# First tiles with weights in ring places, and ScalarE's high parts ahead of GELU in the up projection

## The chip, the cores and the metric

The kernel runs on one core of one Trainium2 chip. The metric is the device time of one execution in microseconds; of several runs the median counts. A profiled execution gives the times of single instructions.

## The reference

One layer of a diffusion backbone over 1024 latent tokens and 128 context tokens, model width 1024, float32: an adaLN-modulated mixer (pooling and mLSTM heads), a residual with layer norm, and then the part that the change touches, a gated ConvFFN of inner width 2816:

```python
def conv_ffn(h, rows, cols, w_up, w_dw, b_dw, w_down):
    up = h @ w_up
    a, g = jnp.split(up, 2, axis=-1)
    g = depthwise_conv_3x3(g, w_dw) + b_dw        # on the latent grid; context: one row
    return (jax.nn.gelu(g) * a) @ w_down
```

Every float32 matrix product is made as three products of a high part (rounded to fp32r) and a low part (the rest): high x high, high x low, low x high.

## The kernel before

The kernel is written by hand for the engines: each engine has its own list of instructions, run strictly in order, and semaphores are the only order between engines. TensorE (PE) multiplies, VectorE (DVE), ScalarE (ACT) and GpSimd (POOL) prepare operands and evacuate PSUM, SP issues the DMAs.

The up projection goes through 22 tiles of 128 inner columns. The first tile (`first_group`) and the second (`plain_tile`) are plain products: four weight blocks q = 0 to 3 of 128 x 512 (two for the gate g, two for the value a), 36 matmuls of 384 columns each per block. The other 20 tiles (5 rounds of 4) use a Strassen-like scheme (`seven`): seven products of half-size blocks, 24 matmuls of 288 columns each, in place of eight. They need sums of the token operand, formed once (`t_sum(q)`, tile `tf`, split into `thi` by ScalarE and `tlo`), and sums of the weights, formed for each tile (`s_sum`, tile `wsum`, by GpSimd). `PRODUCTS` lists the seven; those numbered 1, 2, 4 and 6 use the token sums.

For each product ScalarE makes the high part of the weight (`s_hi`, `next_hi`: a copy to fp32r), and GpSimd the low part (`s_low`: raw minus high). Weight parts lie in a ring of four places, `xslot(n)`, n counting the products on through the tiles; a high part may be written when the product four back is done.

In a tile ScalarE's list is: copies of finished products out of PSUM in turn with the high parts of products 4, 5, 6; then the copy of product 3 (`gs`), the high part of the next tile's product 0, GELU of the tile before (`gelu`, which waits for that tile's convolution), the next tile's high parts 1 and 2, `acc_init` (first convolution tap), the copy of `val`, high part 3. VectorE's list in a tile: the convolution of the tile before (`conv`, 8 latent steps and 2 context steps), one step of another matrix product (`ada3`, in the first four rounds), the `c22` add, `u_make` (GELU times value), `load_taps`, the `c12` add. GpSimd's: low parts 4, 5, 6; then in every second tile `t_parts` (four subtractions for the down projection's weights), in the others `t_low` (two); then sums and low parts 0 to 3 of the next tile (`ahead`). TensorE waits ahead of product 1 for the `c12` add of the tile before and ahead of product 6 for the `c22` add of its own tile.

In the plain tile before the change the four weight blocks used two places, `whi`/`wlo` 0 and 1, those of the first tile, through `plain_hi(n, free)` on ScalarE and `lo(n)` on GpSimd. `t_lo` for token sums 0 and 1 ran on GpSimd between them, for sums 3 and 2 on VectorE behind `u_make(0, 0)`.

Of the kernel before, what the change touches and what calls it, by code (L numbers as in the profile page):

```python
# [5 lines left out]
F32 = mybir.dt.float32  # L6
# [111 lines left out]
def layer(nc, x_prompt, x_sample, c, state_C, state_n, state_m, c_ctx, w_ada, b_ada, w_in, b_gates,  # L118
          w_qk_conv, hn_g, w_pool, pool_scale, w_out, ln1_g, ln1_b, w_up, w_dw, b_dw, w_down,
          ln2_g, ln2_b, inv_count, y_prompt, y_sample, new_C, new_n, new_m, scan_rows, gate_rows, pool_out, x1_rows, u_rows, t_rows):  # L120
    with ExitStack() as stack, nc.allow_non_contiguous_dma(reason="normaliser column of the state, stabiliser rows"):
# [201 lines left out]
        def xslot(n):  # L323

            slot = n % 4
            return (whi[:, slot, :], wlo[:, slot, :]) if slot < 2 else (xhi[:, slot - 2, :], xlo[:, slot - 2, :])

# [141 lines left out]
        def grp(g):  # L469
            return slice(g * GN, (g + 1) * GN)  # L470
# [181 lines left out]
        def raw_wait(eng, n):  # L652

            eng.wait_ge(raw_in[n % RAWN], 16 * (n // RAWN + 1))
# [7 lines left out]
        def _(sp):  # L662
# [187 lines left out]
            def load_st(n):  # L850
                for half in range(2):
                    sp.dma_start(st[:, 2 * half:2 * half + 2, :].rearrange("p a n -> p (a n)"),
                                 w_down[0, bass.ds(P * n + half * KF * P, P), :]).then_inc(st_in, 16)
# [40 lines left out]
            load_st(0)  # L894
            for blk in range(N_ADA3):
                with sp.Fori(2 * blk, 2 * blk + 2) as b:
                    for jj in range(N_BODY):
                        up_loads(b, jj, blk)
# [169 lines left out]
        def _(pe):  # L1068
# [429 lines left out]
            def plain_tile():  # L1498
                for q in range(4):
                    wait_lo(pe, U_UP + 4 + q)  # L1500
                    if q == 0:
                        pe.wait_ge(g_out, 1)
                    if q == 2:
                        pe.wait_ge(val_copied, V_0 + 1)
                    for g in range(NG):
                        for k in range(KT // 2):
                            kk = (q % 2) * KT // 2 + k
                            for a, b in ((whi, h2hi), (whi, h2lo), (wlo, h2hi)):
                                last = mm(ps[:, 3 * (q // 2) + g, 0:GN], a[:, q % 2, k * P:(k + 1) * P], b[:, kk, grp(g)],
                                          start=(kk == 0 and a is whi and b is h2hi), stop=(kk == KT - 1 and a is wlo))  # L1510
                    last.then_inc(pe_unit, 1)

            def seven(b, jj, aux=None):

                j, done = N_BODY * b, jj + 1
                for n, (bank, (b_hi, b_lo), _) in enumerate(PRODUCTS):
# [14 lines left out]
                    if n in (1, 2):  # L1531
                        pe.wait_ge(tlo_pool, L_0 + n)
                    elif n in (4, 6):
                        pe.wait_ge(tlo_dve, L_0 + 2)
# [104 lines left out]
        def _(act):  # L1639
# [295 lines left out]
            modulate2(NT - 1)  # L1935
# [19 lines left out]
            def plain_hi(n, free):  # L1955
                raw_wait(act, n)
                act.wait_ge(pe_unit, free)
                fn(whi[:, n % 2, :], raw[:, n % 4, :], ACT.Copy).then_inc(whi_ready, 1)
# [18 lines left out]
            def next_hi(b, jj, n):  # L1977
                if jj < N_BODY - 1:
                    s_hi(b, jj + 1, n)
                else:  # L1980
                    s_hi(b + 1, 0, n)
# [62 lines left out]
            def seven(b, jj, end=False, aux=None, split=False):  # L2044
# [4 lines left out]
                fn(ps[:, PB:PB + 2, 0:TC], ps[:, PA:PA + 2, 0:TC], ACT.Copy).then_inc(x1_copied, 1)  # L2049
                s_hi(b, jj, 4)  # L2050
# [14 lines left out]
                if end:  # L2065
                    both_hi(D_U1, 0)
                else:
                    next_hi(b, jj, 0)
                gelu(j + (N_PLAIN + jj - 1))
                if end:  # L2070
                    both_hi(D_U1, 1)
                else:
                    next_hi(b, jj, 1)
                    next_hi(b, jj, 2)
# [12 lines left out]

            act.wait_ge(pe_unit, U_UP + 2)
# [3 lines left out]
            plain_hi(U_UP + 4, U_UP + 2)  # L2092
            plain_hi(U_UP + 5, U_UP + 2)
# [4 lines left out]
            plain_hi(U_UP + 6, U_UP + 5)  # L2098
            t_hi(3)
            plain_hi(U_UP + 7, U_UP + 6)  # L2100
# [3 lines left out]
            s_hi(0, 0, 0)  # L2104
            gelu(0)
            act.wait_ge(pe_unit, U_S)
            s_hi(0, 0, 1)
# [3 lines left out]
            t_hi(2)  # L2111
            act.wait_ge(g_out, 2)
            acc_init(1, 1)
            with act.Fori(0, BODIES - 1) as b:
                for jj in range(N_BODY):
                    seven(b, jj, split=jj % 2 == 1)
# [45 lines left out]
        def _(pool):  # L2162
# [180 lines left out]
            def t_lo(q):  # L2343
                pool.wait_ge(thi_ready, T_0 + T_ORDER.index(q) + 1)
                if q < 2:
                    pool.wait_ge(t_ready, T_0 + q + 2)
                sub_hi(tlo[:, q, :, :], tf[:, q, :, :], thi[:, q, :, :]).then_inc(tlo_pool, 1)
# [81 lines left out]
            lo(U_UP + 4)  # L2429
            lo(U_UP + 5)  # L2430
            t_lo(0)
            lo(U_UP + 6)
            lo(U_UP + 7)
            t_lo(1)
# [33 lines left out]
        def _(dve):  # L2468
# [562 lines left out]
            dve.wait_ge(h2lo_ready, NT)  # L3031
            t_sum(0)
            t_sum(1)
            t_sum(3)
            conv(0, 0)
            t_sum(2)
            u_make(0, 0)
            load_taps(1)
            for q in (3, 2):
                dve.wait_ge(thi_ready, T_0 + T_ORDER.index(q) + 1)  # L3040
                tt(tlo[:, q, :, :], tf[:, q, :, :], thi[:, q, :, :].bitcast(F32), ALU.subtract).then_inc(tlo_dve, 1)
# [246 lines left out]
```

## Time and profile before

| | us |
|---|---|
| runs of the kernel, median (lowest to highest of 3) | 1379.21 (1375.27 to 1379.88) |
| the profiled execution, own time | 1377.72 |
| its span, first to last instruction | 1376.0 |
| TensorE busy | 1274.1 |
| VectorE busy | 1028.5 |
| GpSimd busy | 677.1 |
| ScalarE busy | 589.6 |

The profiled execution lies within the runs. Busy times are sums over the span; engines overlap, so what a stage costs is read from the engine that ends last in it. The up projection's tiles lie between about 590 and 1115 us.

### The profile page before, as it was taken

The page shows a single profiled execution, that of the slowest core. Times are in us where ns is not written, and L with a number is a line of the kernel's source. Part 1 is how long each engine was busy: PE and PEld are TensorE (multiplying, and loading weights), DVE is VectorE, ACT ScalarE, POOL GpSimd, SP SyncE. Part 2 cuts the span into 40 slices and gives each one's busy share as a digit, 9 for nine tenths or more (in the row PEclk, how much of TensorE's full clock was granted, in tenths as well). Part 3 has the DMA queues.
Part 4 walks back from the last instruction along what each step waited for, and adds up shares of the span by engine and source line. Part 5 has one row for each costly group of instructions (what it writes and reads, how often), then busy time and mean ns, then how long its engine had stood idle before and what let it go on. Part 6 is the DMA issues. An engine that isn't in the chain of part 4 may idle for free.

```text
span 1376.0 us, 21762 instructions
## 1 busy us (share of the span) xinstructions
PE 1274.1 (93%) x7739; PEld 1178.0 (86%) x7739; DVE 1028.5 (75%) x1510; ACT 589.6 (43%) x1019; POOL 677.1 (49%) x507
## 2 busy tenths in 40 slices
PE   5899899988999699998799999999999999999994
PEld 3689899878988577898799999999999988888883
DVE  7565749674567688879978778877884789888688
ACT  5442123343435735444344444444453455445430
POOL 1001999333334131228869787888777874200001
PEclk9899999998999899999899999999999999999998
DMA  9433231363325253111353454436453579946691
GB/s 342 143 93 85 65 87 51 101 213 92 102 85 182 94 185 107 62 62 31 119 171 135 155 174 145 158 130 201 139 172 111 187 248 349 351 125 220 231 336 77
DMA packets 164339, 210.28 MB, mean 153 GB/s; under 512 B 10567, under 2 KB 101795, under 8 KB 164003
## 3 DMA queue, kind: packets, MB, share of 16 engines
q1 hardware_dynamic: 163774, 204.47, 45.3%
q0 software_dynamic: 288, 4.72, 0.9%
q8 instruction: 46, 0.75, 0.2%
q14 instruction: 34, 0.28, 0.1%
q10 hardware_dynamic: 197, 0.06, 0.0%
HBM read 161.49 MB, written 47.72 MB: 152 GB/s over the span
## 4 chain that ended last, share of the span: by engine, by line
PE 71%; DVE 13%; issue 4%; POOL 4%; DMA 4%; ACT 3%; SPq 0%; DVEq 0%; POOLq 0%; ACTq 0%
PE ps L1545 10%; PE ps L1543 10%; PE ps L1544 10%; PE ps L1199 10%; PE ps L1576 5%; PE ps L1578 5%; PE ps L1577 5%; DVE qk L2665 2%; DVE aacc L2683 2%; PE ps L1151 2%; DMA adaw<-in_w_ada 1%; PE ps L1110 1%; PE ps L1419 1%; PE ps L1421 1%; PE ps L1420 1%
## 5 line engine op out<-in xcount | busy, mean ns | idle before, releaser
L2977 DVE SCALAR_TENSOR_TENSOR ps<-gs,taps,ps 128x945 f32<-128x945 f32 (+2 forms) x176 | 215.9, 1226 | 56.8 <-ACT ps L1953 51.3
L1199 PE MATMUL ps<-h1hi,whi 128*128 128x384 f32 x432 | 155.1, 359 | 0.0
L1199 PE MATMUL ps<-h1lo,whi 128*128 128x384 f32 x432 | 147.6, 342 | 0.0
L1199 PE MATMUL ps<-h1hi,wlo 128*128 128x384 f32 x432 | 147.5, 341 | 0.0
L2318 POOL TENSOR_TENSOR rstd<-mv,neghalf 128x1 f32<-128x1 f32 x27 | 27.5, 1017 | 243.5 <-DVE mv L3151 165.7
L1576 PE MATMUL ps<-dwhi,uhi 128*128 128x512 f32 x290 | 113.0, 390 | 1.3 <-POOL dwlo L2170 1.3
L1578 PE MATMUL ps<-dwhi,ulo 128*128 128x512 f32 x290 | 112.8, 389 | 0.0
L1577 PE MATMUL ps<-dwlo,uhi 128*128 128x512 f32 x290 | 112.8, 389 | 0.0
L1543 PE MATMUL ps<-thi,xhi 128*128 128x288 f32 x320 | 95.4, 298 | 4.1 <-issue 4.1
L2170 POOL TENSOR_TENSOR wlo<-raw,whi 128x512 fp32r<-128x512 f32 x46 | 69.8, 1518 | 59.4 <-ACT whi L1648 29.1
L1543 PE MATMUL ps<-thi,whi 128*128 128x288 f32 x320 | 94.2, 294 | 2.0 <-POOL wlo L2170 2.0
L1545 PE MATMUL ps<-thi,xlo 128*128 128x288 f32 x320 | 95.3, 298 | 0.0
L1544 PE MATMUL ps<-tlo,xhi 128*128 128x288 f32 x320 | 95.2, 297 | 0.0
L1545 PE MATMUL ps<-thi,wlo 128*128 128x288 f32 x320 | 94.4, 295 | 0.0
L1544 PE MATMUL ps<-tlo,whi 128*128 128x288 f32 x320 | 94.2, 294 | 0.0
L2683 DVE SCALAR_TENSOR_TENSOR aacc<-adaw,colv,aacc 128x512 f32<-128x512 f32 x84 | 85.3, 1055 | 2.3 <-DMA adaw<-in_w_ada 1.5
L1199 PEld LDWEIGHTS ps<-h1hi,whi 128*128 128x128 f32 x432 | 83.4, 193 | 2.0 <-issue 0.2
L1199 PEld LDWEIGHTS ps<-h1lo,whi 128*128 128x128 f32 x432 | 83.5, 193 | 1.8 <-issue 0.3
L1199 PEld LDWEIGHTS ps<-h1hi,wlo 128*128 128x128 f32 x432 | 83.4, 193 | 0.0
L1648 ACT ACTIVATE whi<-raw 128x512 fp32r<-128x512 f32 x42 | 26.2, 627 | 132.5 <-PE ps L1199 131.5
L1543 PE MATMUL ps<-h2hi,xhi 128*128 128x288 f32 x240 | 71.4, 298 | 2.8 <-POOL xlo L2170 2.8
L1545 PE MATMUL ps<-h2hi,wlo 128*128 128x288 f32 x240 | 71.5, 298 | 0.0
(425 smaller groups left out, 3999.3 us busy)
## 6 DMA issues: line engine op xcount, KB each, us to landing
raw<-in_w_up SPq DMA_DIRECT2D x78, 256.0 KB, 4.5
u_rows<-val SPq DMA_DIRECT2D x22, 576.0 KB, 2.9
adaw<-in_w_ada SPq DMA_DIRECT2D x24, 512.0 KB, 4.0
st<-in_w_down SPq DMA_DIRECT2D x22, 512.0 KB, 4.3
t_rows<-st SPq DMA_DIRECT2D x11, 1024.0 KB, 5.0
raw<-in_w_in SPq DMA_DIRECT2D x40, 256.0 KB, 4.2
w_raw<-in_w_down SPq DMA_DIRECT2D x33, 256.0 KB, 5.0
v_raw<-u_rows SPq DMA_DIRECT2D x33, 256.0 KB, 4.7
```

Source lines behind the costliest of these rows:

```text
L1151: last = mm(ps[:, 3 * tile + g, 0:GN], a[:, n % 2, k * P:(k + 1) * P], b[:, kk, grp(g)], start=(kk == 0 and a is whi and b is h1hi), stop= ...
L1199: last = mm(ps[:, bank, 0:GN], a[:, n % 2, k * P:(k + 1) * P], b[:, kk, grp(g)], start=(kk == 0 and a is whi and b is h1hi), stop=(kk == K ...
L1543: mm(out, hi_w[:, ks], b_hi[:, k, cols], start=(n < 2 and k == 0), stop=False, skip_group_check=True)
L1544: mm(out, hi_w[:, ks], b_lo[:, k, cols], start=False, stop=False, skip_group_check=True)
L1545: last = mm(out, lo_w[:, ks], b_hi[:, k, cols], start=False, stop=(k == KH - 1), skip_group_check=True)
L1576: mm(out, u_hi, w_hi, start=start, stop=False, skip_group_check=True)
L1577: mm(out, u_hi, w_lo, start=False, stop=False, skip_group_check=True)
L1578: return mm(out, u_lo, w_hi, start=False, stop=stop, skip_group_check=True)
L2170: return nc.gpsimd.tensor_tensor(out, full, hi_part.bitcast(F32), ALU.subtract)
L2665: last = stt(dst[:, o], src[:, i_], w[a], dst[:, o], ALU.mult, ALU.add)
L2683: last = stt(out, src, s_col, out, ALU.mult, ALU.add)
L2977: step(stt(a3[:, ro, co], g3[:, ri, ci], taps[:, tap:tap + 1], a3[:, ro, co], ALU.mult, ALU.add), 2 + m)
```

## The change

Four things are done.

- The plain tile's weight blocks take the ring places 2, 3, 1 and 2 (`plain_slot`), and their high parts 0 and 1 are made ahead of the last `modulate2`. GpSimd makes all four low parts (`plain_lo`) in one row.
- All four `t_lo` are on VectorE, `t_lo(0)` ahead of the first convolution, `t_lo(1)`, `t_sum(2)`, `t_lo(2)` and `t_lo(3)` behind `u_make(0, 0)`; `t_sum(3)` follows the first convolution. ScalarE's `t_hi(3)` is later, and `t_hi(2)` stands in the first seven-product tile, behind its first copy.
- SP waits for all four token sums ahead of the loads of the seven-product loop.
- In every tile but the last, ScalarE makes the high parts of the next tile's products 1 and 2 ahead of GELU.

```diff
+        def plain_slot(q):
+
+            return xslot((2, 3, 1, 2)[q])
...
             load_st(0)
+            sp.wait_ge(t_ready, T_0 + 4)
...
                     if q == 2:
                         pe.wait_ge(val_copied, V_0 + 1)
+                    hi_w, lo_w = plain_slot(q)
                     for g in range(NG):
                         for k in range(KT // 2):
                             kk = (q % 2) * KT // 2 + k
-                            for a, b in ((whi, h2hi), (whi, h2lo), (wlo, h2hi)):
-                                last = mm(ps[:, 3 * (q // 2) + g, 0:GN], a[:, q % 2, k * P:(k + 1) * P], b[:, kk, grp(g)],
-                                          start=(kk == 0 and a is whi and b is h2hi), stop=(kk == KT - 1 and a is wlo))
+                            for n, (a, b) in enumerate(((hi_w, h2hi), (hi_w, h2lo), (lo_w, h2hi))):
+                                last = mm(ps[:, 3 * (q // 2) + g, 0:GN], a[:, k * P:(k + 1) * P], b[:, kk, grp(g)],
+                                          start=(kk == 0 and n == 0), stop=(kk == KT - 1 and n == 2))
...
-                    if n in (1, 2):
-                        pe.wait_ge(tlo_pool, L_0 + n)
-                    elif n in (4, 6):
-                        pe.wait_ge(tlo_dve, L_0 + 2)
+                    if n in (1, 2, 4, 6):
+                        pe.wait_ge(tlo_dve, L_0 + (1, 2, 4, 6).index(n) + 1)
...
                 modulate2(t - 1)
                 norm2(t)
-            modulate2(NT - 1)
...
-            def plain_hi(n, free):
-                raw_wait(act, n)
+            def plain_hi(q, free):
+                raw_wait(act, U_UP + 4 + q)
                 act.wait_ge(pe_unit, free)
-                fn(whi[:, n % 2, :], raw[:, n % 4, :], ACT.Copy).then_inc(whi_ready, 1)
+                fn(plain_slot(q)[0], raw[:, q, :], ACT.Copy).then_inc(whi_ready, 1)
...
                 fn(ps[:, PB:PB + 2, 0:TC], ps[:, PA:PA + 2, 0:TC], ACT.Copy).then_inc(x1_copied, 1)
+                if first_tile:
+                    t_hi(2)
                 s_hi(b, jj, 4)
...
                     next_hi(b, jj, 0)
+                    next_hi(b, jj, 1)
+                    next_hi(b, jj, 2)
                 gelu(j + (N_PLAIN + jj - 1))
                 if end:
                     both_hi(D_U1, 1)
-                else:
-                    next_hi(b, jj, 1)
-                    next_hi(b, jj, 2)
...
+            plain_hi(0, U_UP)
+            plain_hi(1, U_UP)
+            modulate2(NT - 1)
             act.wait_ge(pe_unit, U_UP + 2)
             fn(wide(gs[:, 0, :]), ps[:, 0:3, 0:GN], ACT.Copy).then_inc(g_out, 1)
             act.wait_ge(g_out, 1)
             acc_init(0, 0)
-            plain_hi(U_UP + 4, U_UP + 2)
-            plain_hi(U_UP + 5, U_UP + 2)
+            plain_hi(2, U_UP + 2)
             act.wait_ge(pe_unit, U_UP + 4)
             fn(wide(val[:, 0, :]), ps[:, 3:6, 0:GN], ACT.Copy).then_inc(val_copied, 1)
             t_hi(0)
             t_hi(1)
-            plain_hi(U_UP + 6, U_UP + 5)
-            t_hi(3)
-            plain_hi(U_UP + 7, U_UP + 6)
+            plain_hi(3, U_UP + 5)
+            s_hi(0, 0, 0)
+            gelu(0)
             act.wait_ge(pe_unit, U_UP + 6)
             fn(wide(gs[:, 1, :]), ps[:, 0:3, 0:GN], ACT.Copy).then_inc(g_out, 1)
             act.wait_ge(pe_unit, U_S - 1)
-            s_hi(0, 0, 0)
-            gelu(0)
+            s_hi(0, 0, 1)
+            t_hi(3)
+            act.wait_ge(g_out, 2)
+            acc_init(1, 1)
             act.wait_ge(pe_unit, U_S)
-            s_hi(0, 0, 1)
             fn(wide(val[:, 1, :]), ps[:, 3:6, 0:GN], ACT.Copy).then_inc(val_copied, 1)
             for n in range(2, 4):
                 s_hi(0, 0, n)
-            t_hi(2)
-            act.wait_ge(g_out, 2)
-            acc_init(1, 1)
-            with act.Fori(0, BODIES - 1) as b:
+            for jj in range(N_BODY):
+                seven(0, jj, split=jj % 2 == 1, first_tile=jj == 0)
+            with act.Fori(1, BODIES - 1) as b:
...
-            def t_lo(q):
-                pool.wait_ge(thi_ready, T_0 + T_ORDER.index(q) + 1)
-                if q < 2:
-                    pool.wait_ge(t_ready, T_0 + q + 2)
-                sub_hi(tlo[:, q, :, :], tf[:, q, :, :], thi[:, q, :, :]).then_inc(tlo_pool, 1)
+            def plain_lo(q):
+                pool.wait_ge(whi_ready, U_UP + 4 + q + 1)
+                hi_w, lo_w = plain_slot(q)
+                sub_hi(lo_w, raw[:, q, :], hi_w).then_inc(wlo_pool, 1)
...
-            lo(U_UP + 4)
-            lo(U_UP + 5)
-            t_lo(0)
-            lo(U_UP + 6)
-            lo(U_UP + 7)
-            t_lo(1)
+            for q in range(4):
+                plain_lo(q)
             ahead(0, 0)
...
             dve.wait_ge(h2lo_ready, NT)
+
+            def t_lo(q, formed):
+
+                dve.wait_ge(thi_ready, T_0 + T_ORDER.index(q) + 1)
+                dve.wait_ge(t_ready, T_0 + formed)
+                tt(tlo[:, q, :, :], tf[:, q, :, :], thi[:, q, :, :].bitcast(F32), ALU.subtract).then_inc(tlo_dve, 1)
+
             t_sum(0)
             t_sum(1)
+            t_lo(0, 2)
+            conv(0, 0)
             t_sum(3)
-            conv(0, 0)
-            t_sum(2)
             u_make(0, 0)
             load_taps(1)
-            for q in (3, 2):
-                dve.wait_ge(thi_ready, T_0 + T_ORDER.index(q) + 1)
-                tt(tlo[:, q, :, :], tf[:, q, :, :], thi[:, q, :, :].bitcast(F32), ALU.subtract).then_inc(tlo_dve, 1)
+            t_lo(1, 3)
+            t_sum(2)
+            t_lo(2, 4)
+            t_lo(3, 3)
             dve.wait_ge(pe_unit, U_S)
```

## Rows read from the trace of the kernel before

**Rows 1.** Stretches: length, busy PE, PEld, DVE, ACT, POOL, PE clock, DMA share, GB/s
```profile
609.90:681.60 71.70, 58.00 (x337) 56.64 (x337) 70.53 (x47) 29.66 (x35) 56.61 (x25) 0.91 0.18 56
687.00:1030.00 343.00, 343.00 (x2591) 343.00 (x2590) 268.95 (x308) 157.37 (x262) 280.58 (x212) 1.00 0.47 158
```

**Rows 2.** Timeline of TensorE in the head: start, duration, instruction, idle before
```profile
636.08 0.69 PE L1509 MATMUL ps<-h2hi,whi 128*128 128x384 f32 x1 [4.35 <-POOL wlo L2170]
...
656.79 0.37 PE L1543 MATMUL ps<-thi,whi 128*128 128x288 f32 x1 [2.05 <-POOL wlo L2170]
...
666.28 0.61 PE L1543 MATMUL ps<-h2hi,xhi 128*128 128x288 f32 x1 [2.78 <-POOL xlo L2170]
...
681.57 0.58 PE L1543 MATMUL ps<-thi,xhi 128*128 128x288 f32 x1 [4.10 <-issue]
```

**Rows 3.** Timeline of VectorE in the head
```profile
609.87 2.55 DVE L2940 TENSOR_TENSOR tf<-h2hi 128x2304 f32<-128x2304 f32 x1
...
617.63 3.68 DVE L2945 TENSOR_TENSOR tf<-h2hi,tf 128x2304 f32<-128x2304 f32 x1
...
627.50 7.39 DVE L2954 TENSOR_TENSOR tf<-tf,h2lo 128x2304 f32<-128x2304 f32 x1
634.82 10.05 DVE L2977 SCALAR_TENSOR_TENSOR ps<-gs,taps,ps 128x945 f32<-128x945 f32 x8
...
655.35 1.35 DVE L2995 TENSOR_TENSOR val<-acc_ctx,val 128x128 f32<-128x128 f32 x1
...
657.90 7.20 DVE L3041 TENSOR_TENSOR tlo<-tf,thi 128x2304 fp32r<-128x2304 f32 x2
...
667.19 9.98 DVE L2977 SCALAR_TENSOR_TENSOR ps<-gs,taps,ps 128x945 f32<-128x945 f32 x8
...
680.72 0.75 DVE L3023 TENSOR_TENSOR val<-val,ps 128x576 f32<-128x576 f32 x1
```

**Rows 4.** Timeline of GpSimd in the head
```profile
625.02 7.46 POOL L2170 TENSOR_TENSOR tlo<-tf,thi 128x2304 fp32r<-128x2304 f32 x1 [2.56 <-DVE tf L2946]
...
638.89 5.14 POOL L2170 TENSOR_TENSOR tlo<-tf,thi 128x2304 fp32r<-128x2304 f32 x1
```

**Rows 5.** Timeline of ScalarE in the head
```profile
604.56 2.90 ACT L1918 ACTIVATE h2f<-ps,adaT,ada1p 128x128 f32<-128x128 f32 x8 [1.53 <-PE ps L1409]
...
655.46 2.13 ACT L1962 ACTIVATE thi<-tf 128x2304 fp32r<-128x2304 f32 x1 [1.17 <-DVE tf L2950]
```

**Rows 6.** Timeline of ScalarE in one tile of the loop
```profile
719.00 0.65 ACT L2058 ACTIVATE x<-ps 128x576 f32<-128x576 f32 x1 [1.93 <-PE ps L1545]
...
723.25 0.39 ACT L1946 ACTIVATE acc_ctx<-acc_ctx,taps 128x128 f32<-128x128 f32 x1
723.54 1.07 ACT L1947 ACTIVATE ps<-ps,taps 128x1024 f32<-128x1024 f32 x1
...
731.47 0.63 ACT L1972 ACTIVATE xhi<-wsum 128x512 fp32r<-128x512 f32 x1 [1.86 <-POOL wsum L2379]
...
734.98 0.64 ACT L2049 ACTIVATE ps<-ps 128x576 f32<-128x576 f32 x1 [0.49 <-PE ps L1545]
```

**Rows 7.** Timeline of GpSimd in the same tile
```profile
730.07 1.29 POOL L2379 TENSOR_TENSOR wsum<-wsum,raw 128x512 f32<-128x512 f32 x1
```

**Rows 8.** Timeline of VectorE in the same tile
```profile
722.88 0.15 DVE L3002 COPY cpair<-colv 128x1 f32 x1 [3.38 <-DMA adaw<-in_w_ada]
...
726.99 0.71 DVE L2995 TENSOR_TENSOR val<-acc_ctx,val 128x128 f32<-128x128 f32 x1
...
728.90 0.74 DVE L3028 TENSOR_TENSOR gs<-x,ps 128x576 f32<-128x576 f32 x1
733.43 10.06 DVE L2977 SCALAR_TENSOR_TENSOR ps<-gs,taps,ps 128x945 f32<-128x945 f32 x8 [3.79 <-ACT ps L1953]
...
748.65 0.74 DVE L3023 TENSOR_TENSOR val<-val,ps 128x576 f32<-128x576 f32 x1
```

**Rows 9.** Timeline of ScalarE in the last round
```profile
1069.73 0.63 ACT L1972 ACTIVATE whi<-wsum 128x512 fp32r<-128x512 f32 x1 [1.87 <-POOL wsum L2379]
...
1073.89 0.64 ACT L2049 ACTIVATE ps<-ps 128x576 f32<-128x576 f32 x1 [1.14 <-PE ps L1545]
```

More of the change, by code:

```diff
@@ L2042, in t_split, with seven @@
                 fn(st_r[:, 3, :], st[:, 2, :], ACT.Copy).then_inc(st_step, 1)
-            def seven(b, jj, end=False, aux=None, split=False):
+            def seven(b, jj, end=False, aux=None, split=False, first_tile=False):
                 j, par = N_BODY * b, jj % 2
```

## The prediction

> **What bounds the kernel now.** I read the table of stretches first [rows 1]. From 687 to 1030 us TensorE is busy 343.00 of 343.00 us at full clock: the up projection's loop is bound by TensorE, and no tile of it can become shorter by work done earlier elsewhere. Ahead of it, from 609.9 to 681.6 us, TensorE is busy 58.00 of 71.7 us, while VectorE is busy 70.53 of them. So the stretch to look at is the head, and its engine is VectorE.
>
> TensorE's own idle times [rows 2] show where the head ends. It waits for GpSimd's low parts (4.35, 2.05 and 2.78 us), but the last and longest wait, up to 681.57, is put down to nothing. The code names it: product 6 of the first seven-product tile waits for `c22_added`, and VectorE's add L3023 runs from 680.72 to 681.47 [rows 3]. That add stands behind the whole of VectorE's list: `t_sum`, the first convolution, `u_make`, two `t_lo`, the memsets, the second convolution. Whatever TensorE gains before it is spent waiting there.
>
> **How VectorE and GpSimd share time.** A `t_sum` step of 2304 columns takes 2.55 us alone [rows 3]. Beside GpSimd's `t_lo` (7.46 us, 5.14 when only the convolution is beside it) the same form takes 7.39 [rows 3, 4]: the one that starts second ends when the first has finished, plus its own time. Beside a weight-sized GpSimd subtraction it takes 3.68, that is 1.13 more. The convolution's 8 steps, whose accumulator lies in PSUM, take 10.05 with GpSimd busy beside them. So each pair of SBUF-only instructions that meets costs VectorE about 1.1.
>
> **The change, first the head.** *Ring places.* The four plain weight blocks get places that are free earlier, and `plain_hi(0)` and `plain_hi(1)` run before the last `modulate2`. ScalarE waited 1.53 us there for the transposes [rows 5]; two high parts take 2 x 0.55 = 1.1 (the loop's high part: 0.63, the next instruction 0.55 after its start [rows 6]). They fit; if that cover were missing, h2 and VectorE's whole list would be 1.1 later. The plain tile then loses its waits and ends about 8 us earlier, which is worth nothing: product 6 of the next tile still waits for VectorE. GpSimd can't spoil this: the last high part it needs, for product 6, follows `t_hi(2)` and two copies on ScalarE, near 663, and three low parts of 1.3 with their meetings end by 669, over 10 us ahead of that wait.
>
> *The low parts of T.* All four `t_lo` are now on VectorE, two of them new there. I add up VectorE's list from 609.87 [rows 3]: 10 `t_sum` steps and 4 low parts at 2.55 are 35.7; the first convolution 10.05 and an estimated 0.9 for its two context taps, 11.0; `u_make` and the taps 2.55 (655.35 to 657.90); the memsets 2.1 (657.90 + 7.20 to 667.19); the second convolution up to the end of the add 14.3 (667.19 to 681.47). That is 65.65. To it come meetings with GpSimd: of its some eight weight-sized instructions I find four beside SBUF-only work beyond the one already inside `u_make`, 4 x 1.13 = 4.5. `t_lo(2)` now waits for ScalarE's `t_hi(2)`, which stands after the copy of product 0 and cannot start before `t_sum(2)` ends: one thi copy, 2.1 [rows 5]. Five hand-overs at an estimated 0.1 are 0.5. Sum 72.75, against 71.6 before: the head ends **1.2 later**. Bounds: no meeting, no wait, 65.65, that is 6 earlier; eight meetings and the 1.1 above, 6 later. I take the middle, since meetings are what rows 3 show whenever both engines have SBUF-only work.
>
> Here stands a rule of the Trainium skill, GPSIMD Engine Reference, § 4.1 Engine selection: elementwise work with two inputs belongs on VectorE, being some two times slower on GpSimd. The rows agree on the price, 5.14 against 2.55 [rows 3, 4]. By the rule the move of two low parts saves 2 x 2.6 = 5.2 us of engine time; by the list above it adds 5.1 to the engine that is last.
>
> *SP's new wait* for `t_ready` holds the loads of the next tile, the `adaw2` load and the store of the next u row. `t_sum(2)` now ends near 658 by my list, and the store and the weight loads ahead of this wait are issued after `u_make`, which is over by 646. Before, `u_make` ended later than that (655.35 plus 2.4), so these loads go out no later than they did: nothing.
>
> **The change, the loop.** This is in every tile. GELU now stands behind `next_hi(1)` and `next_hi(2)`. The latter needs GpSimd's second weight sum and product 5 of the running tile. Behind GELU stand, in order: `u_make`, the taps and the `c12` add on VectorE, for which TensorE's product 1 of the next tile waits, and ScalarE's `acc_init`, for which the next convolution waits.
>
> Leg A. In a tile where GpSimd also forms the four down-projection parts (every second one) the high part of product 2 starts at 731.47, released by GpSimd's sum [rows 6, 7]. GELU ran at 723.25, 8 us ahead of it. GpSimd's chain starts from TensorE's product 2 (copy at 719.00) and moves with TensorE, so 731.47 stays. Then: high part 0.55, GELU 1.36 (723.25 to 724.61), start of `u_make` to end of `c12` 2.65 (726.99 to 728.90 + 0.74 [rows 8]), signals 0.1: 736.13. Product 0 of the next tile was done at 734.95 [rows 6]. TensorE stands **1.2 us**. Before, `c12` ended at 729.64, 5.3 ahead of that.
>
> Leg B. `acc_init` before stood only behind the high part; 731.47 + 0.55 to 733.43 gives it 1.4 [rows 6, 8]. Now it follows `c12`: the convolution starts at 736.13 + 0.05 + 1.4 = 737.6 instead of 733.43, 4.15 later. From there to the end of the `c22` add it took 15.95 (733.43 to 748.65 + 0.74 [rows 8]), ada3 and its meetings with GpSimd inside. So `c22` ends at 753.55. Product 6 is due five products after 734.95; five products are 719.00 to 734.98, 15.98, so at 750.95, and with leg A at 752.15. TensorE stands another **1.4 us**. Bounds: 0, if the meetings in ada3 vanish in the new alignment, and 3.0, if the two aacc steps wait once more each.
>
> Leg C. A later `u_make` holds SP's store of u, then the store of the parts, then the loads, `adaw2` last; VectorE waited 3.38 us for `adaw2` in such a tile [rows 8]. Between 0 and 1.6 per pair; I take 0, because TensorE's stalls of legs A and B move everything else by as much.
>
> In the tiles without the four parts the second sum comes about when product 5 ends, and the same chain gives `c12` over 1 us ahead of product 1: no stall.
>
> Pairs: rows like 731.47 recur seven times in the four rounds with ada3 (731.47, 776.01 and so on to 998). The first pair is free, as TensorE is late there anyhow. 7 x (1.2 + 1.4) = 18.2. The last round has no ada3; there the high part starts at 1069.73 and product 0 is done at 1073.85 [rows 9], the chain of 4.66 ends at 1074.4: 0.5, twice, 1.0.
>
> Sum: 1.2 + 18.2 + 1.0 = 20.4. The profiled execution took 1377.72 us (1.7 around its span of 1376.0), within 0.1% of the median of three, 1379.21. 1377.72 + 20.4 = **1398**.
>
> **Rivals.** *Only leg A.* The convolution and ada3 meet GpSimd less and `c22` stays ahead: 1.2 + 7 x 1.2 + 1.0 = 10.6, so 1388. For it: without any meeting ada3's pair took 1.4 less in the head. Against: GpSimd is busy 280.58 of 343 us [rows 1].
>
> *Faster: the head pays.* VectorE without GpSimd's 5 to 7 us instructions beside it: its list ends up to 6 earlier, at 675.6, and TensorE starts product 6 then; if GELU's delay also stays under cover, 1372. It decides where the loop costs less than 0.7 a pair. For it: the largest meeting (7.39) does go away. The rule of the Trainium skill quoted above (GPSIMD Engine Reference, § 4.1) points to this side too. Against: leg A is a plain chain of measured durations, and nothing in it shrinks because the head is shorter.
>
> *No change that can be told.* The head gains its 6 and leg A alone is paid, 9.4: 1381.
>
> *Worse: the clock.* A TensorE stall of 2.05 us left the next matmul at 0.37 us; after one of 2.78 the same form takes 0.61, after 4.10 it takes 0.58 [rows 2]: the engine had stood still and came back at the lower level, 1.2 GHz. The granted clock of 0.91 over 71.7 us [rows 1] is 6.5 us lost, about 2.1 for each of the three longer stalls. If leg B reaches 2.8 by its upper bound, each pair costs 1.4 + 2.1 more: 7 x 3.5 = 24.5, so 1422.
>
> **Numbers.** Both legs 0.55, leg A alone 0.18, the clock 0.07, no change 0.09, faster 0.11. A measurement of this kernel tells 0.3%, some 4 us, from nothing. Slower 0.80, same 0.09, faster 0.11. The range leaves out the faster case, half of "no change" and half of the clock case: 1382 to 1412. The likeliest case alone: 1390 to 1408.
>
> **What would show it.** In the profile after: product 6 of the first seven-product tile starts near 682.7, with a long TensorE idle in front. In the loop TensorE is no longer 100% busy; it waits some 1.2 us ahead of product 1 of every second tile, and about as long ahead of product 6 of the same tile; GELU starts right after the second high part. The forecast is wrong if the loop shows no TensorE idle, or if VectorE's `c22` add in the head ends well before 680.

## The result: slower by 1.9%

| | before | after |
|---|---|---|
| median of the runs | 1379.55 us (4 runs) | 1405.6 us (4 runs, 1402.03 to 1406.78) |
| profiled execution, own time | 1377.72 us | 1406.78 us |
| its span | 1376.0 us | 1405.1 us |

The ratio of the times is 1.0194, 95% interval 1.0175 to 1.0213. The forecast was 1398 with a range of 1382 to 1412. The sign came, and 26 us instead of 20; two of the forecast's three legs came as described, the third was taken as nothing and is the largest.

The table of stretches of the changed kernel answers to [rows 1] (columns as there); its stretches are the head and the loop:

```profile
609.90:683.00 73.10, 54.88 (x333) 53.77 (x333) 69.67 (x52) 28.40 (x33) 43.00 (x24) 0.89 0.15 48
689.00:1050.00 361.00, 341.89 (x2539) 338.24 (x2538) 270.34 (x299) 153.50 (x257) 278.60 (x210) 1.00 0.45 142
```

TensorE, which had no idle time in the loop before, now stands 19.1 us of 361 there. In the head GpSimd is relieved of 13.6 us and the stretch is no shorter.

**The head.** TensorE's timeline shows two long waits in place of the four of [rows 2] (and one of 1.10): one for a low part of GpSimd, and the last, longest one, which ends at the same add of VectorE:

```profile
656.35 0.40 PE L1547 MATMUL ps<-h2hi,xhi 128*128 128x288 f32 x1 [3.52 <-POOL xlo L2176]
...
681.58 0.58 PE L1547 MATMUL ps<-thi,xhi 128*128 128x288 f32 x1 [13.45 <-issue]
```

VectorE's list answers to [rows 3]:

```profile
608.06 2.55 DVE L2941 TENSOR_TENSOR tf<-h2hi 128x2304 f32<-128x2304 f32 x1
...
648.06 3.54 DVE L2950 TENSOR_TENSOR tf<-tf,h2lo 128x2304 f32<-128x2304 f32 x1
...
657.35 6.12 DVE L3038 TENSOR_TENSOR tlo<-tf,thi 128x2304 fp32r<-128x2304 f32 x2 [2.19 <-ACT thi L1965]
...
675.57 1.91 DVE L2983 SCALAR_TENSOR_TENSOR acc_ctx<-gs,taps,acc_ctx 128x127 f32<-128x127 f32 x2
...
677.63 3.18 DVE L3008 SCALAR_TENSOR_TENSOR aacc<-adaw,cpair,aacc 128x512 f32<-128x512 f32 x2
680.74 0.74 DVE L3024 TENSOR_TENSOR val<-val,ps 128x576 f32<-128x576 f32 x1
```

From 608.06, where `t_sum` starts, to 681.58 it is 73.52 us, against 71.70 before: 1.8 longer. Experiment 1 shows what these 1.8 are made of.

**The loop.** TensorE's timeline; its idle times between 690 and 1130 us that are longer than 0.2 us, but for seven that repeat those of 834.65 and 852.06:

```profile
731.95 0.50 PE L1547 MATMUL ps<-thi,whi 128*128 128x288 f32 x1 [2.88 <-issue]
...
780.54 0.37 PE L1547 MATMUL ps<-thi,xhi 128*128 128x288 f32 x1 [2.11 <-issue]
...
834.65 0.37 PE L1547 MATMUL ps<-thi,xhi 128*128 128x288 f32 x1 [1.10 <-DVE gs L3029]
...
852.06 0.37 PE L1547 MATMUL ps<-thi,xhi 128*128 128x288 f32 x1 [1.28 <-issue]
...
882.24 0.40 PE L1547 MATMUL ps<-thi,whi 128*128 128x288 f32 x1 [0.90 <-DVE gs L3029]
...
971.57 0.37 PE L1547 MATMUL ps<-thi,xhi 128*128 128x288 f32 x1 [1.54 <-issue]
...
1075.08 0.40 PE L1547 MATMUL ps<-h2hi,xhi 128*128 128x288 f32 x1 [1.20 <-DVE adaT L3064]
...
1101.44 0.37 PE L1547 MATMUL ps<-thi,xhi 128*128 128x288 f32 x1 [0.66 <-DVE gs L3029]
...
1122.36 0.40 PE L1547 MATMUL ps<-h2hi,whi 128*128 128x288 f32 x1 [1.49 <-ACT growT L2125]
```

Four places are to be told apart. Product 1 of every second tile, released by VectorE's `c12` add (`gs`): leg A of the forecast, four times 0.9 to 1.1. Product 6 of the same tile, 17.4 us later: leg B, six times 1.27 to 1.29. Product 6 of the tiles between (2.88, 2.11, 1.54, and four of 0.16 to 0.18): this is leg C, which the forecast took as nothing. And three waits in the last round.

A wait delays by more than its idle time: matmuls follow each other every 0.13 us but last 0.29, and the first one after a wait is followed 0.21 later, so 0.16 + 0.08 = 0.24 comes on top. After the wait of 2.88 the matmuls last 0.44 and follow each other every 0.24, until 735.4: from 732 to 756 us the granted clock is 0.93, 1.7 us lost.

One pair of tiles shows the mechanism. ScalarE, answering to [rows 6]: GELU (L1949, L1950) stands behind the high part that GpSimd's sum releases.

```profile
877.72 0.63 ACT L1975 ACTIVATE whi<-wsum 128x512 fp32r<-128x512 f32 x1 [1.86 <-POOL wsum L2384]
878.25 0.39 ACT L1949 ACTIVATE acc_ctx<-acc_ctx,taps 128x128 f32<-128x128 f32 x1
878.54 1.06 ACT L1950 ACTIVATE ps<-ps,taps 128x1024 f32<-128x1024 f32 x1
```

GpSimd in the same tile, answering to [rows 7]:

```profile
876.32 1.28 POOL L2384 TENSOR_TENSOR wsum<-wsum,raw 128x512 f32<-128x512 f32 x1
```

VectorE, answering to [rows 8]: it stands 5.10 us for GELU, and TensorE's product 1 starts at 882.24, when the add of 881.44 ends.

```profile
879.73 0.52 DVE L2996 TENSOR_TENSOR val<-acc_ctx,val 128x128 f32<-128x128 f32 x1 [5.10 <-ACT ps L1950]
...
881.44 0.74 DVE L3029 TENSOR_TENSOR gs<-x,ps 128x576 f32<-128x576 f32 x1
883.80 10.06 DVE L2978 SCALAR_TENSOR_TENSOR ps<-gs,taps,ps 128x945 f32<-128x945 f32 x8 [1.61 <-ACT ps L1956]
893.89 1.65 DVE L2983 SCALAR_TENSOR_TENSOR acc_ctx<-gs,taps,acc_ctx 128x127 f32<-128x127 f32 x2
...
898.87 0.74 DVE L3024 TENSOR_TENSOR val<-val,ps 128x576 f32<-128x576 f32 x1
```

From the end of GpSimd's sum, 877.60, to product 1 it is 4.64 us (4.82 in the tile of 834.65); the forecast's chain made 4.77 of it (731.36 to 736.13). From the convolution's start to the end of the `c22` add it is 15.81 us, and product 6 starts 0.10 later.

Leg C is read from SP's queue (issue time, time to issue, line, transfer), here ahead of the wait that ends at 780.54:

```profile
760.28 0.37 SPq L852 DMA_DIRECT2D u_rows<-val  x1
760.91 0.41 SPq L865 DMA_DIRECT2D t_rows<-st_r  x1
766.08 1.20 SPq L856 DMA_DIRECT2D st<-in_w_down  x2
...
770.52 1.45 SPq L881 DMA_DIRECT2D adaw<-in_w_ada  x1
```

The store of u waits for `u_make`. Behind it the load of `st` waits 5.2 us until the parts' store is complete, and the weights and `adaw2` stand behind that load. Before, the load of `st` waited as long behind the parts' store (751.97 to 757.12), but the store of u in front of them came 8.9 us earlier:

```profile
751.34 0.37 SPq L848 DMA_DIRECT2D u_rows<-val  x1
...
757.12 1.20 SPq L852 DMA_DIRECT2D st<-in_w_down  x2
```

In the changed kernel VectorE then waits for `adaw`, and its `c22` add ends at 780.44:

```profile
776.14 0.15 DVE L3003 COPY cpair<-colv 128x1 f32 x1 [1.19 <-DMA adaw<-in_w_ada]
...
776.46 3.31 DVE L3008 SCALAR_TENSOR_TENSOR aacc<-adaw,cpair,aacc 128x512 f32<-128x512 f32 x2
779.70 0.74 DVE L3024 TENSOR_TENSOR val<-val,ps 128x576 f32<-128x576 f32 x1
```

The first matmul of the down projection comes at 1115.3 us before and 1144.7 after. The stretch from `t_sum`'s start to it, called the up stretch below, is 505.4 us before and 536.7 after; what follows it is unchanged (260.7 and 260.4).

### The profile page after: what moved, and what is told of

Its sections match the earlier page's. It is cut to its first block, busy times and chain, and to the rows that moved or that the text cites. A ratio compares the mean times of both kernels' runs of the same rounds, so it can differ in the third digit from the quotient of the medians.

```text
span 1405.1 us, 21709 instructions
## 1 busy us (share of the span) xinstructions
PE 1280.0 (91%) x7739; PEld 1179.4 (84%) x7739; DVE 1041.4 (74%) x1512; ACT 589.0 (42%) x1019; POOL 663.7 (47%) x505
## 4 chain that ended last, share of the span: by engine, by line
PE 44%; POOL 19%; issue 14%; DVE 14%; DMA 4%; ACT 4%; POOLq 0%; SPq 0%; DVEq 0%; ACTq 0%
PE ps L1204 10%; POOL wsum L2384 6%; PE ps L1580 5%; PE ps L1582 5%; PE ps L1581 5%; POOL wlo L2176 4%; POOL xlo L2176 3%; DVE qk L2666 2%; DVE aacc L2684 2%; PE ps L1156 2%; PE ps L1547 2%; PE ps L1549 2%; PE ps L1548 2%; DMA adaw<-in_w_ada 1%; PE ps L1424 1%
## 5 line engine op out<-in xcount | busy, mean ns | idle before, releaser
L2176 POOL TENSOR_TENSOR wlo<-raw,whi 128x512 fp32r<-128x512 f32 x43 | 58.5, 1361 | 72.8 <-ACT whi L1975 32.5
L1547 PEld LDWEIGHTS ps<-thi,xhi 128*128 128x128 f32 x320 | 61.1, 191 | 27.7 <-issue 23.8
```

Of the source, the lines that this page charges most:

```text
L1547: mm(out, hi_w[:, ks], b_hi[:, k, cols], start=(n < 2 and k == 0), stop=False, skip_group_check=True)
L2176: return nc.gpsimd.tensor_tensor(out, full, hi_part.bitcast(F32), ALU.subtract)
```

## The experiments

Theory G: the place of GELU in ScalarE's list is the whole loss, and the changed head is about neutral. Rival H: the head, or lateness that it hands on through VectorE and SP, is the loss. Rival K: VectorE and GpSimd collide more in the new alignment.

**1. GELU alone put back**, in the changed kernel (`e1_gelu_first`):

```diff
                     next_hi(b, jj, 0)
-                    next_hi(b, jj, 1)
-                    next_hi(b, jj, 2)
                 gelu(j + (N_PLAIN + jj - 1))
                 if end:
                     both_hi(D_U1, 1)
+                else:
+                    next_hi(b, jj, 1)
+                    next_hi(b, jj, 2)
```

> The changed kernel with GELU back in its old place: behind the high part of product 0, ahead of those of products 1 and 2. Everything in the head stays changed. Theory G (the loss is GELU's place in ScalarE's list; the head alone costs its 1.8 us from the last h2 low part to product 6 of the first seven-product tile): 1379 to 1383 us, no TensorE idle in the loop after that product. Rival H (the two low parts moved to VectorE and SP's wait put VectorE and the loads late, and the loop never makes it up): 1400 or more, with the idle ahead of products 1 and 6 still there. Rival K (the earlier high parts let GpSimd's low parts fall beside VectorE's SBUF-only work): 1379 to 1383 as well.

Measured: 1378.34 us, ratio 0.999 (0.9971 to 1.001); up stretch 504.2. The stretch of [rows 1] is full again:

```profile
687.00:1030.00 343.00, 343.00 (x2585) 342.62 (x2585) 272.23 (x306) 157.81 (x263) 282.12 (x213) 1.00 0.47 158
```

H falls: the head stays changed here and costs nothing that can be told. In this profile it is even shorter than before. From `t_sum`'s start at 613.34 to product 6 it is 70.67 us, and 70.67 in experiment 10 too, against 71.70 before and 73.52 in the changed kernel:

```profile
684.01 0.58 PE L1547 MATMUL ps<-thi,xhi 128*128 128x288 f32 x1 [10.20 <-issue]
```

Up to the context steps behind the second convolution VectorE's list has the same times as in the changed kernel, to 0.02 us. Then these steps take 0.74 instead of 1.91 and ada3's 1.41 instead of 3.18:

```profile
680.84 0.74 DVE L2984 SCALAR_TENSOR_TENSOR acc_ctx<-gs,taps,acc_ctx 128x127 f32<-128x127 f32 x2
...
681.83 1.41 DVE L3009 SCALAR_TENSOR_TENSOR aacc<-adaw,cpair,aacc 128x512 f32<-128x512 f32 x2
```

GpSimd stands idle beside them, since the high part of product 1 comes behind GELU:

```profile
683.61 1.27 POOL L2177 TENSOR_TENSOR wlo<-wsum,whi 128x512 fp32r<-128x512 f32 x1 [3.47 <-ACT whi L1975]
```

In the changed kernel the high part is earlier, and GpSimd works without a break from 670 to 680 us. So GELU's place costs 2.85 us in the head as well, by meetings of VectorE and GpSimd, as rival K says.

**2. GELU alone moved**, in the kernel before (`e2_order_only`): the same lines the other way round, as in the change, and nothing else of it.

> The kernel before with the order of ScalarE's list alone changed: high parts 1 and 2 of the next tile ahead of GELU, head untouched. Theory G: nearly the whole loss, 1402 to 1407 us, with TensorE idle of about 1.1 us ahead of product 1 or product 6 of the even tiles' successors and 1.3 ahead of product 6 of the odd tiles. Rival H: 1378 to 1383. Rival K: 1402 to 1407 too.

Measured: 1408.68 us, a little above G's 1402 to 1407; ratio 1.0216 (1.018 to 1.0252); up stretch 535.1, with the same waits:

```profile
807.80 0.37 PE L1543 MATMUL ps<-thi,whi 128*128 128x288 f32 x1 [1.27 <-issue]
...
838.18 0.37 PE L1543 MATMUL ps<-thi,xhi 128*128 128x288 f32 x1 [1.11 <-DVE gs L3027]
```

The head is 74.43 us here, 2.7 longer than before. One edit makes the whole loss, and undoing it removes it.

**3. GELU between the two high parts** (`e3_gelu_mid`):

```diff
                     next_hi(b, jj, 1)
-                    next_hi(b, jj, 2)
                 gelu(j + (N_PLAIN + jj - 1))
...
+                else:
+                    next_hi(b, jj, 2)
```

> The changed kernel with GELU between the high parts of products 1 and 2. The first is released by GpSimd's first sum, 2.5 us ahead of the second sum, so GELU starts 2.5 to 3 us earlier than in the changed kernel, and the c12 add with it. Theory G: leg A (1.1 us to spare by 1.4 then) is gone, leg B (1.3) shrinks to 0 to 0.3 a pair: 1380 to 1386 us. Rival K: GpSimd's low part of product 1 is as early as in the changed kernel, so at least half of the loss stays: 1390 to 1400. Rival H: 1400 or more.

Measured: 1386.78 us, 0.8 above G's range and below K's; ratio 1.0057 (1.0038 to 1.0077); up stretch 516.8. One idle time per pair is left, ahead of product 6 of the odd tiles:

```profile
843.75 0.37 PE L1547 MATMUL ps<-thi,xhi 128*128 128x288 f32 x1 [1.27 <-issue]
```

Of the 26 us, 19 hang on the high part of product 2 alone, the one that waits for GpSimd's second sum. Leg A and leg C are gone. Leg B stands as before, although the expectation had it at 0 to 0.3. VectorE's timeline ahead of that wait:

```profile
826.88 10.06 DVE L2979 SCALAR_TENSOR_TENSOR ps<-gs,taps,ps 128x945 f32<-128x945 f32 x8 [1.61 <-ACT ps L1956]
836.98 2.59 DVE L2984 SCALAR_TENSOR_TENSOR acc_ctx<-gs,taps,acc_ctx 128x127 f32<-128x127 f32 x2
...
842.90 0.74 DVE L3025 TENSOR_TENSOR val<-val,ps 128x576 f32<-128x576 f32 x1
```

The convolution starts 0.47 us after product 1 (826.41), in the changed kernel 1.56 after it. But it takes 16.76 to the end of the `c22` add instead of 15.81, most of that in the two context steps, 2.59 against 1.65. What the earlier start gives, these take. GpSimd's two subtractions into `st_r` run beside them here (835.47 to 838.13); in the changed kernel those end at 894.10, as the context steps begin.

**4. GpSimd's second sum earlier** (`e4_parts_late`): GELU behind both high parts, but GpSimd forms the down projection's parts behind the second sum instead of ahead of the sums.

```diff
-            def ahead(b, jj):
+            def ahead(b, jj, between=None):
...
+                    if n == 1 and between is not None:
+                        between()
```

> The changed kernel with GELU left behind both high parts, but GpSimd's parts for the down projection (four or two subtractions) moved from ahead of the next tile's first sum to behind its second. Theory G with the chain through GpSimd: the second high part is then released by product 5 and no longer by the second sum, 2.9 us earlier in the tiles with four parts. Leg A vanishes, leg B nearly: 1381 to 1390 us. If what releases the second high part is not the cause, and the loss hangs on how the two engines collide (K) or on the head (H): 1400 or more. A third way: the parts end later, their store and the loads queued behind it on SP are later, and the adaw2 wait ahead of c22 grows: 1390 to 1400.

Measured: 1403.7 us, ratio 1.0151 (1.0107 to 1.0195). G's number missed: 1403.7 lies in the range given for K and H, and the trace shows the third way of the expectation. Legs A and B are gone, as they should be, but the wait ahead of product 6 of the even tiles is now in every pair, 1.65 to 3.24 long:

```profile
830.88 0.37 PE L1547 MATMUL ps<-thi,whi 128*128 128x288 f32 x1 [1.83 <-issue]
```

Ahead of it VectorE waits for `adaw2`:

```profile
826.69 0.15 DVE L3004 COPY cpair<-colv 128x1 f32 x1 [3.11 <-DMA adaw<-in_w_ada]
```

SP had issued it late, behind the load of `st` that is issued 5.9 us after the parts' store:

```profile
811.12 0.41 SPq L865 DMA_DIRECT2D t_rows<-st_r  x1
817.01 0.91 SPq L856 DMA_DIRECT2D st<-in_w_down  x2
...
820.67 1.39 SPq L881 DMA_DIRECT2D adaw<-in_w_ada  x1
```

The profiled execution is the slowest of four (1392.92 to 1410.97). In five places behind these waits and the `adaT` one, 11 to 13 matmuls follow each other every 0.24 us instead of 0.13, some 6.7 us in all.

**5. The same, with SP's load of `st` behind the loads of the weights and `adaw2`** (`e5_parts_late_loads`):

```diff
+                if (jj % 2 == 0) if blk is not None else (jj == 0):
+                    sp.wait_ge(st_out, 64 * b + (SI_0 + 32 * (jj // 2)))
+                    load_st(2 * b + jj // 2)
...
-                    sp.wait_ge(st_out, 64 * b + (SI_0 + 32 * (jj // 2 + 1)))
-                    load_st(2 * b + (jj // 2 + 1))
```

> The kernel with GpSimd's parts late (GELU still behind both high parts), and one thing more: SP's load of the next st block, which waits for the store of the parts, stands behind the next tile's weight loads and adaw2 load, no longer ahead of them. Theory G with leg C (the late u_make holds the store, the store holds the st load, and that held the weights and adaw2, so c22 of the even tiles was late by 1.7 to 3.2 us): legs A and B are already gone in that kernel, leg C goes now: 1380 to 1387 us, no idle ahead of product 6 of the even tiles. If the late parts themselves or collisions on the SBUF side are the cause: 1398 to 1406, as without this edit.

Measured: 1381.48 us, ratio 1.0015 (0.9997 to 1.0033). The loop has no idle time; one of the last round's three is left:

```profile
1055.31 0.40 PE L1547 MATMUL ps<-h2hi,xhi 128*128 128x288 f32 x1 [1.21 <-DVE adaT L3065]
```

With the second sum and the loads out of the way GELU may stand behind both high parts. The two chains together are the loop's whole loss.

**6. Less ada3** (`e6_ada3_one_column`), in the changed kernel:

```diff
-                    out = aacc2[blk][w][:, :]
-                    last = stt(out, adaw2[:, :], cpair[:, w:w + 1], out, ALU.mult, ALU.add)
+                    out = aacc2[blk][w][:, 0:1]
+                    last = stt(out, adaw2[:, 0:1], cpair[:, w:w + 1], out, ALU.mult, ALU.add)
```

> The changed kernel with the two accumulation steps of ada3 cut to one column of 512 each (511 columns of that product are left out; waits, copies and loads stay). Theory G: what is behind the convolution on VectorE gets 1.3 to 3.2 us shorter, so leg B (ahead of product 6 of the odd tiles) vanishes and leg C loses most; leg A stays and shows in every pair, 7 x 1.2, and the last round's 3.8 stays: 1390 to 1396 us. If the idle ahead of product 6 had another cause than the VectorE list behind the convolution: 1400 to 1406.

Measured: 1395.06 us, ratio 1.012 (1.0081 to 1.0159). The number came, its parts did not: leg A shows once, not in every pair, and the waits ahead of product 6 shrink to 0.3 in one tile and 0.55 in the other without going:

```profile
739.19 0.37 PE L1547 MATMUL ps<-thi,xhi 128*128 128x288 f32 x1 [2.37 <-DVE gs L3029]
```

The legs do not look like independent terms: a wait at product 6 of one tile leaves less of the one at the next product 1. It fits that in the changed kernel leg A is absent in the pairs in which leg C is long.

**7. A shorter head** (`e7_early_add`): experiment 1, and the `c22` add of the first seven-product tile ahead of the second convolution instead of behind it; VectorE's first two rounds are unrolled for that, and product 4 waits for all four `t_lo`.

```diff
             t_lo(1, 3)
             t_sum(2)
-            t_lo(2, 4)
             t_lo(3, 3)
+            t_lo(2, 4)
...
+                if early:
+                    c22_add()
```

> A version that could beat both: the changed kernel with GELU in its old place, t_lo(3) ahead of t_lo(2) on VectorE, and in the first seven-product tile alone the c22 add ahead of the second convolution. If the head is bound by VectorE's list through that add, as said: product 6 starts near the end of product 5 and no longer behind the convolution, 12 us earlier; then product 1 of the next tile waits for the c12 add, which is still behind the convolution, about 5 us earlier than now. 1372 to 1376 us. If the time saved is given back at the next c22 add: 1377 to 1380.

Measured: 1375.38 us, ratio 0.997 (0.9954 to 0.9986), the fastest of all and within the 1372 to 1376 expected; up stretch 501.9, 2.3 less than in experiment 1. The add (started at 669.10) no longer sets the head's end, and the next wait of the list takes most of the gain:

```profile
684.70 0.61 PE L1547 MATMUL ps<-thi,whi 128*128 128x288 f32 x1 [5.36 <-DVE gs L3037]
```

**8. The loads moved, GELU and GpSimd's parts left as in the change** (`e8_late_gelu_early_loads`): the lines of experiment 5 on the changed kernel.

> The changed kernel (GELU behind both high parts, the four down-projection parts where they were), with one thing added: SP loads the next raw down-projection weights behind the next tile's weight and adaw2 loads instead of ahead of them. Theory G in its present form: the wait ahead of product 6 of even tiles (up to 2.9 us, leg C) came through SP's queue and goes away; leg A (about 1.1 recorded, ahead of product 1, released by VectorE's gs) then shows in every pair, and leg B (1.28 ahead of product 6 of odd tiles) stays. Seven pairs of some 2.7, 19, the last round 3.8, against the 1378.3 of the kernel with GELU ahead: 1397 to 1403. Rival S: SP's order is the whole loss, also of legs A and B, because everything that is late in the tile is late through a DMA: 1382 to 1388. Rival K (VectorE and GpSimd collide more, the loads have no part in it): as the changed kernel, 1404 to 1408.

Measured: 1418.49 us, ratio 1.0294 (1.0271 to 1.0317): all three theories missed. GpSimd forms the parts ahead of its sums here, and now it waits for the late `st`:

```profile
828.97 1.29 POOL L2406 TENSOR_TENSOR st<-st 128x512 f32<-128x512 f32 x1 [1.50 <-DMA st<-in_w_down]
...
837.13 1.29 POOL L2384 TENSOR_TENSOR wsum<-wsum,raw 128x512 f32<-128x512 f32 x1
```

Its second sum is later by that, and TensorE's product 1 with it:

```profile
843.25 0.37 PE L1547 MATMUL ps<-thi,xhi 128*128 128x288 f32 x1 [2.47 <-DVE gs L3029]
```

From the sum's end, 838.42, to product 1 it is 4.83 us, as in the changed kernel. So the run answers its question in a way it wasn't made for. VectorE's wait for `adaw2` is gone, leg C's cause with it, and leg A stands in every pair, twice as long (2.28 to 2.50), because the head of its chain was delayed. Ahead of other products TensorE waits 0.78 to 1.83 four times for GpSimd's low parts, and behind three of the long waits 13 or 14 matmuls run at half rate.

**9. The same with less ada3** (`e9_one_column_early_loads`): the lines of experiments 6 and 8.

> As the run before this one, and ada3's two accumulation steps of a tile take 1 of 512 columns (the other 511 are left out, so that this matrix product is not computed). Theory G: with 1.6 us less work on VectorE between the convolution and the c22 add, leg B (product 6 of odd tiles) goes, and leg A alone is left: 1.1 to 1.3 recorded ahead of product 1 in each of seven pairs, and 3.8 in the last round: 1389 to 1394. If leg A and leg B are one lateness that shows at whichever wait comes first (rival), a pair still costs 1.5 or more, and the time is 1394 or more. If the SP order was the whole loss of the run with one column alone (1395.1), 1380 to 1385.

Measured: 1417.86 us, ratio 1.0292 (1.0269 to 1.0315). It has experiment 8's fault, waits of 2.28 to 2.51 ahead of product 1 from the second pair on, so G's 1389 to 1394 missed and it gives no price for leg A alone. One thing it does show: with ada3 nearly gone leg B falls from 1.28 to 0.31.

**10. GELU late in the last round alone** (`e10_late_last_round`), in the changed kernel:

```diff
                     next_hi(b, jj, 0)
-                    next_hi(b, jj, 1)
-                    next_hi(b, jj, 2)
+                    if late:
+                        next_hi(b, jj, 1)
+                        next_hi(b, jj, 2)
                 gelu(j + (N_PLAIN + jj - 1))
...
+                elif not late:
+                    next_hi(b, jj, 1)
+                    next_hi(b, jj, 2)
```

> The changed kernel with GELU behind both high parts in the last round alone (three tiles); in the four rounds with ada3 GELU is back behind the first high part. Theory G: the last round's three stalls by themselves, 1.2 (adaT), 0.7 (VectorE's gs) and 1.5 (the copy of growT on ScalarE), with 0.16 more each: 3.8 over the 1378.3 of the kernel with GELU ahead throughout, 1381 to 1383.5, and no TensorE idle between 690 and 1050 us. Rival: these stalls stand there because the whole loop comes late into the last round, and without that lateness they vanish: 1377 to 1379.5.

Measured: 1380.91 us, a tenth below G's range; ratio 1.0027 (1.0012 to 1.0042). No idle time from 690 to 1045 us; then the same three, 1.20, 0.66 and 1.44:

```profile
1046.47 0.40 PE L1547 MATMUL ps<-h2hi,xhi 128*128 128x288 f32 x1 [1.20 <-DVE adaT L3068]
```

They belong to the last round itself, and come to 3.30 + 3 x 0.24 = 4.0 us.

## Why the prediction was right in its sign and short in its size

| term | forecast | in the profiled execution |
|---|---|---|
| head | +1.2 | +1.8 |
| leg A in the loop | 7 x 1.2 = 8.4 | 4 waits, 4.2 + 4 x 0.24 = 5.2 |
| leg B | 7 x 1.4 = 9.8 | 6 waits, 7.7 + 6 x 0.24 = 9.1 |
| leg C | 0 | 7 waits, 7.2 + 7 x 0.24 = 8.9, and 1.7 of clock |
| last round | +1.0 | 3 waits, 3.35 + 3 x 0.24 = 4.1 |
| code ahead of the change | 0 | -1.8 |
| sum | 20.4 | 29.0 (own times: 1406.78 - 1377.72 = 29.1) |

That the time fell into the range is in part luck: legs A and B were counted 3.9 too high together, leg C and the last round 13.7 too low, and in the profiled execution the code ahead of the change came out 1.8 shorter.

- **The head** came near its number by another way. The add ends at 681.48, 73.42 after `t_sum`'s start (forecast 72.75); `t_lo(2)` waits 2.19 (forecast 2.1); the meetings with GpSimd are there, 3.54 against 2.56 us for the same form. But the stretch from the second convolution to the add, taken over from before as 14.3, takes 15.92, and 13.08 in experiment 1. The forecast put GELU's place at nothing there. It costs 2.85 (73.52 against 70.67), and the head's own change makes the head 0.9 to 1.0 shorter (70.67 against 71.70 with GELU first, 73.52 against 74.43 with GELU late), where the forecast had it 1.2 longer. In the whole kernel this gain can't be told from nothing (0.999, 0.9971 to 1.001).
- The rule of the Trainium skill, GPSIMD Engine Reference, § 4.1 Engine selection, has two-input elementwise work on VectorE; the head's 1.0 us points its way, but no run has that move without the rest of the head's change.
- **The ring places and SP's new wait** were forecast as worth nothing. No run has them alone; they are part of the 1.0. Of GpSimd's waits one of 3.52 us is left, and TensorE waits 13.45 at product 6.
- **Leg A and leg B** are the forecast's chains, to 0.2 us in each link. Their number was wrong: seven of each were counted, four and six came, since the wait at one place of a pair takes from the next. Experiments 3, 4 and 8 move GELU, the sum, or the load ahead of the sum, and leg A follows each time.
- **Leg C is the step whose failure cost most.** The forecast found the chain (store of u, store of the parts, load of `st`, weights, `adaw2`) and bounded it at 0 to 1.6 a pair, then took 0 "because TensorE's stalls of legs A and B move everything else by as much". They don't. The three long waits are 2.88, 2.11 and 1.54, two of them above the bound, and the term is 10.6 with the clock. What is late there is `u_make`, which waits for GELU in every tile, and in the pairs with a long leg C there was no leg A to make up for it. Experiments 4 and 5 differ in the place of SP's load alone, and by 22 us, the slower matmuls behind the waits included.
- **The last round** was costed by the same chain, 0.5 twice. Two waits were overlooked: the add into `adaT` on VectorE, which stands behind `u_make` and so behind GELU, and ScalarE's copy of `growT`, which stands behind GELU in its list, and TensorE waits for both (1.20 and 1.49). The third, 0.66, is what was forecast. Experiment 10 shows them by themselves.
- **The clock rival** came in one place of the loop only, after the 2.88 us wait; the other waits, up to 2.11, left the matmuls at 0.37 to 0.40 and then 0.29.
- The 1.8 us that the profiled execution gained ahead of `t_sum` are no effect that can be told: `t_sum` starts at 608.06 in the changed kernel, at 607.49 to 614.18 in the nine experiments with the same code ahead of it, and at 609.87 and 611.97 in the two profiles with the old code.
- In the rival *Only leg A*, ada3's two steps were said to take 1.4 less in the head. They take 1.42 there, and 3.02 and 3.31 in the loop's tiles at 723 and 745 us: 1.6 and 1.9 less.

Rival K has a part: 2.85 us in the head (experiment 1). In the loop of the changed kernel the work between the convolution's start and the `c22` add is no longer than forecast (15.81 us, 15.95 there), so leg B there comes from the later start. In experiment 3 the same work took 0.95 longer in another alignment, and kept leg B alive. The trace puts the two `st_r` subtractions beside the context steps there; no run takes them away. A price for leg A without the others was not measured either.

## What to carry to other kernels

An instruction put behind another on an engine with its own ordered list inherits that one's wait: before GELU is moved behind a high part, look at who releases the high part and how long before TensorE needs what hangs on GELU. Then follow the delayed instruction into every list behind it, the DMA queue's above all, where a store that waits for it holds unrelated loads. And relieving an engine that does not end its stage gives little: here the whole change of the head is worth 1.0 us in the profiles and nothing that can be told in the time, while taking the last add out from behind the convolution made the up stretch another 2.3 us shorter.

## What was unexpected of the hardware

The length of a wait did not decide whether TensorE fell to the lower level, 1.2 GHz, and the first matmul behind it did not show it. In experiment 4 the wait of 3.24 us was followed at once by matmuls of 0.58 and 0.44 us. Those of 1.83, 2.15 and 1.77 were followed by 0.37 to 0.40 and then 0.29, and 1.0 to 1.4 us later by 13 matmuls of 0.44: from 830.9 to 832.2 the granted clock was 1.00, from 832.3 to 835.3 it was 0.50. Behind waits of 1.65, 1.68 and 2.64 nothing slowed. In experiment 9 matmuls were slow at once behind waits of 2.09 and 2.32 and 0.8 and 1.1 us after two of the three waits of about 2.5; behind the third and behind two of 2.28 they were not. No run was made for this.
